# Feed-forward entries in a two-block kernel: both input parts in one matmul from the first row on, and inverse roots by Ln and Exp

## The diff under test

Rows 0 and 1 of the feed-forward halves take the form `mm2` as the others do, so their two turns on VectorE take the loop's order with two reductions. In `root` the inverse root is made on ScalarE alone, as exp(-0.5 ln(v)), with the set of tables that has both; `rsb` comes out ready for use, and VectorE's `root` with its reciprocals goes. In the first turn of a half ScalarE splits slab 5 ahead of the root instead of behind it. In the mixer, `xroot_ready` is raised as soon as `rsb` is there, and `rsc` follows by another Ln and Exp.

```diff
@@ -359,7 +359,7 @@
 
         xhi_done, xlo_done, xsq_ready, xss_ready = sem("xhi_done"), sem("xlo_done"), sem("xsq_ready"), sem("xss_ready")
         gate_joined, gate_scaled = sem("gate_joined"), sem("gate_scaled")
-        xss_done, xroot_ready, rsb_ready = sem("xss_done"), sem("xroot_ready"), sem("rsb_ready")
+        xss_done, xroot_ready = sem("xss_done"), sem("xroot_ready")
         ga_ready, up_ready, f_out = sem("ga_ready"), sem("up_ready"), sem("f_out")
         out_ready, last_out, tail_scaled, stored = sem("out_ready"), sem("last_out"), sem("tail_scaled"), sem("stored")
         spread_copied = sem("spread_copied")
@@ -648,21 +648,21 @@
                         square(j)
 
             def root(e, columns=False):
-                act.activation(warm[:, 1:2], warm[:, 0:1], ACT.Sqrt)
+                act.preload_act_table_set("natural_log_exp_and_others")
                 act.wait_ge(xss_done, e + 1)
-                last = act.activation(rsb, PS[:, 0, 0:T2], ACT.Sqrt, bias=eps_col, scale=1.0 / D)
+                step.step(act.activation(rsb, PS[:, 0, 0:T2], ACT.Ln, bias=eps_col, scale=1.0 / D))
+                act.activation(rsb, rsb, ACT.Exp, scale=-0.5).then_inc(xroot_ready, 1)
                 if columns:
-                    last = act.activation(rsc, PS[:, 1, 0:2], ACT.Sqrt, bias=eps_col, scale=1.0 / D)
-                last.then_inc(xroot_ready, 1)
+                    step.step(act.activation(rsc, PS[:, 1, 0:2], ACT.Ln, bias=eps_col, scale=1.0 / D))
+                    step.step(act.activation(rsc, rsc, ACT.Exp, scale=-0.5))
 
             def ffn(base, f0, e):
                 def turn(g, f, b, d, more=True):
                     if more:
                         split(g.at(LEAD))
+                        split(g.at(LEAD + 1))
                     if b == 0 and not d:
                         root(e)
-                    if more:
-                        split(g.at(LEAD + 1))
                     act.wait_ge(ga_ready, f + 1)
                     act.activation(sg[:, b, :], sg[:, b, :], ACT.Silu).then_inc(sg_ready, 1)
                     if d and more:
@@ -715,7 +715,6 @@
 
                 split(base.at(LEAD))
                 root(e, True)
-                act.preload_act_table_set("natural_log_exp_and_others")
                 for k in range(1, 4):
                     split(base.at(k + LEAD))
                 act.wait_ge(f_out, lay * 4 + 4)
@@ -1210,42 +1209,28 @@
                 low(6)
                 low(7)
 
-            def root(e, columns=False):
-                dve.wait_ge(xroot_ready, e + 1)
-                if columns:
-                    dve.reciprocal(rsc, rsc)
-                dve.reciprocal(rsb, rsb).then_inc(rsb_ready, 1)
-                dve.wait_ge(rsb_ready, e + 1)
-
             def ffn(base, f0, e):
                 def joined(bank):
 
                     return PS[:, bank, :].rearrange("p (two t) -> p t two", two=2)
 
-                def turn(g, f, b, d, wide=False, more=True):
+                def turn(g, f, b, d, more=True):
                     entry = b == 0 and not d
                     if more:
                         split(g.at(LEAD))
-                    if entry:
-                        root(e)
-                    elif more:
+                    if more and not entry:
                         split(g.at(LEAD + 1))
                     dve.wait_ge(w_used, g.n + 1)
-                    if wide:
-                        v = f + 1 - 2 * (f0 // FF + 1)
-                        dve.tensor_reduce(sg[:, b, :], joined(4 + b), AX_X, ALU.add).then_inc(gate_joined, 1)
-                        dve.wait_ge(gate_joined, v)
-                        dve.tensor_tensor(sg[:, b, :], sg[:, b, :], rsb, ALU.mult).then_inc(ga_ready, 1)
-                        dve.wait_ge(sg_ready, f + 1)
-                        dve.tensor_tensor(sg[:, b, :], sg[:, b, :], rsb, ALU.mult).then_inc(gate_scaled, 1)
-                        dve.wait_ge(w_used, g.n + 2)
-                        dve.tensor_reduce(hf[:, b, :], joined(6 + b), AX_X, ALU.add).then_inc(up_ready, 1)
-                        dve.wait_ge(gate_scaled, v)
-                    else:
-                        dve.tensor_tensor(sg[:, b, :], PS[:, 4 + b, 0:T2], rsb, ALU.mult).then_inc(ga_ready, 1)
-                        dve.wait_ge(w_used, g.n + 2)
-                        dve.tensor_tensor(hf[:, b, :], PS[:, 6 + b, 0:T2], rsb, ALU.mult).then_inc(up_ready, 1)
-                        dve.wait_ge(sg_ready, f + 1)
+                    dve.tensor_reduce(sg[:, b, :], joined(4 + b), AX_X, ALU.add).then_inc(gate_joined, 1)
+                    dve.wait_ge(gate_joined, f + 1)
+                    if entry:
+                        dve.wait_ge(xroot_ready, e + 1)
+                    dve.tensor_tensor(sg[:, b, :], sg[:, b, :], rsb, ALU.mult).then_inc(ga_ready, 1)
+                    dve.wait_ge(sg_ready, f + 1)
+                    dve.tensor_tensor(sg[:, b, :], sg[:, b, :], rsb, ALU.mult).then_inc(gate_scaled, 1)
+                    dve.wait_ge(w_used, g.n + 2)
+                    dve.tensor_reduce(hf[:, b, :], joined(6 + b), AX_X, ALU.add).then_inc(up_ready, 1)
+                    dve.wait_ge(gate_scaled, f + 1)
                     dve.wait_ge(up_ready, f + 1)
                     dve.tensor_tensor(hf[:, b, :], hf[:, b, :], sg[:, b, :], ALU.mult).then_inc(hf_ready, 1)
                     if d and more:
@@ -1261,9 +1246,9 @@
                 with dve.Fori(0, FF // 2 - 1 - ends) as i:
                     for b in range(2):
                         g = base.at(ffn_g(2 + b))
-                        turn(Slab(g.turn + i, g.slot), f0 + i * 2 + 2 + b, b, True, True)
+                        turn(Slab(g.turn + i, g.slot), f0 + i * 2 + 2 + b, b, True)
                 for f in range(FF - 2, FF) if ends else ():
-                    turn(base.at(ffn_g(f)), f0 + f, f % 2, True, True, f < FF - 1)
+                    turn(base.at(ffn_g(f)), f0 + f, f % 2, True, f < FF - 1)
                 if f0 + FF < 2 * LAYERS * FF:
                     split(base.at(FFN_SLABS - 1 + LEAD))
 
@@ -1280,7 +1265,7 @@
                     dve.tensor_tensor(nL[:, c, 0:T2], zf[:, c, 0:T2], f32(nH[:, c, 0:T2]), ALU.subtract).then_inc(zlo_ready, 1)
 
                 split(base.at(LEAD))
-                root(e, True)
+                dve.wait_ge(xroot_ready, e + 1)
                 for h in range(4):
                     dve.wait_ge(w_used, base.at(h).n + 1)
                     dve.tensor_tensor(heads(fz, h), tiled(PS[:, 4 + h, 0:T2]), tiled(rsb), ALU.mult).then_inc(f_out, 1)
@@ -2140,6 +2125,8 @@
                 slabs = [base.at(i) for i in range(4)]
 
                 def chunk(i, k):
+                    if not columns:
+                        return mm2(banks[i], slabs[i], k, k == 0, k == DC - 1)
                     return mm3(PS[:, banks[i], 0:T2], slabs[i], k, zH[:, k, 0:T2], zL[:, k, 0:T2], k == 0, k == DC - 1)
 
                 pe.wait_ge(lo_ready, slabs[3].n + 1)
```

## The computation

```python
for l in range(DEPTH):                     # DEPTH = 2
    x = x + 0.5 * swiglu(rmsnorm(x, ffn1_norm[l]), ffn1_w_gate[l], ffn1_w_up[l], ffn1_w_down[l])
    h = rmsnorm(x, mix_norm[l])
    x = x + hybrid_mixer(h, w_in[l], ...)
    x = x + 0.5 * swiglu(rmsnorm(x, ffn2_norm[l]), ffn2_w_gate[l], ffn2_w_up[l], ffn2_w_down[l])
return rmsnorm(x, final_norm)
```

## The kernel as it stood

| | |
|---|---|
| median of 3 runs | 1564.13 us (1563.82 to 1564.41) |
| the profiled execution | 1566.56 us |
| its span | 1564.8 us |
| TensorE busy, of the span | 1546.2 us, 99% |
| VectorE busy | 1206.4 us, 77% |
| ScalarE busy | 893.3 us, 57% |
| TensorE's granted clock, mean | 0.996 of full speed |

### Profiler output for the unedited kernel

How to read it: one execution, slowest core, us unless ns; L and a number is a source line. 1 busy time by engine, 2 the same in 40 slices (tenths; PEclk the granted TensorE clock), 3 DMA queues, 4 the chain that set the end, 5 groups by cost and what they waited for, 6 DMA issues and landing times.

```text
span 1564.8 us, 29395 instructions
## 1 busy us (share of the span) xinstructions
PE 1546.2 (99%) x10965; PEld 1440.8 (92%) x10965; DVE 1206.4 (77%) x1876; ACT 893.3 (57%) x1412; POOL 56.1 (4%) x70
## 2 busy tenths in 40 slices
PE   8999999999999999999999999999999999999998
PEld 8888889999889999999999999999999999999997
DVE  5666676778778877898778877888778787788775
ACT  6656565687785444487646444464445865454443
POOL 0000000000001000004000000000000030000000
PEclk9999999999999999999999999999999999999999
DMA  6553225465444656555564666556555654656552
GB/s 223 153 155 105 70 68 152 159 195 182 156 141 152 203 185 199 179 157 177 149 197 156 204 185 199 178 176 200 182 190 161 193 159 149 202 164 209 179 186 81
DMA packets 74289, 262.45 MB, mean 168 GB/s; under 512 B 8480, under 2 KB 10400, under 8 KB 74208
## 3 DMA queue, kind: packets, MB, share of 16 engines
q1 hardware_dynamic: 68064, 244.37, 50.0%
q0 software_dynamic: 3824, 14.05, 2.7%
q10 hardware_dynamic: 2320, 2.91, 0.7%
HBM read 258.16 MB, written 1.05 MB: 166 GB/s over the span
## 4 chain that ended last, share of the span: by engine, by line
PE 91%; ACT 3%; DVE 3%; issue 1%; ACTq 1%; DMA 1%; SPq 0%; DVEq 0%
PE PS L1801 19%; PE PS L1793 16%; PE PS L1795 16%; PE PS L1794 16%; PE PS L1802 10%; PE PS L2083 3%; PE PS L2014 1%; PE PS L2101 1%; ACT w_hi L592 1%; PE PS L2253 1%; PE PS L2004 1%; DMA raw<-stream 1%; PE PS L1993 1%; PE PS L1990 1%; PE PS L1991 1%
## 5 line engine op out<-in xcount | busy, mean ns | idle before, releaser
L1117 DVE TENSOR_TENSOR w_lo<-raw,w_hi 128x1024 fp32r<-128x1024 f32 x462 | 565.9, 1234 | 98.3 <-ACT w_hi L592 92.9
L592 ACT ACTIVATE w_hi<-raw 128x1024 fp32r<-128x1024 f32 x462 | 485.6, 1053 | 78.5 <-DMA raw<-stream 32.8
L1801 PE MATMUL PS<-Y,w_hi 128*128 128x512 f32 x1280 | 450.4, 393 | 0.0
L1793 PE MATMUL PS<-Y,w_hi 128*128 128x256 f32 (+1 forms) x1468 | 430.1, 293 | 4.7 <-DVE Y L1132 1.7
L1795 PE MATMUL PS<-Y,w_lo 128*128 128x256 f32 (+1 forms) x1468 | 417.4, 284 | 0.0
L1794 PE MATMUL PS<-Y,w_hi 128*128 128x256 f32 (+1 forms) x1468 | 417.1, 284 | 0.0
L1802 PE MATMUL PS<-Y,w_lo 128*128 128x256 f32 x1280 | 359.1, 281 | 0.0
L1793 PEld LDWEIGHTS PS<-Y,w_hi 128*128 128x128 f32 x1468 | 277.5, 189 | 11.6 <-issue 5.4
L1801 PEld LDWEIGHTS PS<-Y,w_hi 128*128 128x128 f32 x1280 | 240.4, 188 | 51.4
L1794 PEld LDWEIGHTS PS<-Y,w_hi 128*128 128x128 f32 x1468 | 277.0, 189 | 1.9 <-issue 0.5
L1795 PEld LDWEIGHTS PS<-Y,w_lo 128*128 128x128 f32 x1468 | 277.5, 189 | 0.0
(11 more groups left out here) (335 smaller groups left out, 1602.9 us busy)
## 6 DMA issues: line engine op xcount, KB each, us to landing
raw<-stream SPq DMA_DIRECT2D x462, 512.0 KB, 4.2
work<-stream POOLq DMA_DIRECT2D x24, 512.0 KB, 4.5
work<-work ACTq DMA_DIRECT2D x10, 136.0 KB, 3.4
out<-zf SPq DMA_DIRECT2D x3, 256.0 KB, 3.1
work<-work ACTq DMA_DIRECT2D x20, 34.0 KB, 2.6
X<-x ACTq DMA_DIRECT2D x2, 272.0 KB, 4.3
X<-x SPq DMA_DIRECT2D x2, 272.0 KB, 4.0
work<-rope SPq DMA_DIRECT2D x1, 544.0 KB, 8.1
```

Source lines behind the costliest of these rows:

```text
L592: act.activation(w_hi[:, s.slot, :], raw[:, s.slot % RAW, :], ACT.Copy).then_inc(hi_ready, 1)
L1117: dve.tensor_tensor(w_lo[:, s.slot, :], raw[:, s.slot % RAW, :], f32(w_hi[:, s.slot, :]), ALU.subtract).then_inc(lo_ready, 1)
L1793: pe.matmul(to, wh, xh, start=start, stop=False, skip_group_check=True)
L1801: pe.matmul(both, wh, Y[:, :, k, 0:T2], start=start, stop=False, skip_group_check=True)
```

## A guess before measuring

TensorE was taken to bound the kernel, with `hL` only just ahead of it at feed-forward entries. Losses of 0.53 + 3 x 0.94 = 3.35 us on 1564.13 gave 1567.5 us, range 1565.5 to 1569.5.

## Timing with the edit

The kernel needs nearly the same time, 0.20% more.

| | before | after |
|---|---|---|
| median of 20 runs each | 1564.47 us (1562.53 to 1566.93) | 1567.82 us (1565.69 to 1570.50) |
| ratio | | 1.0020, 95% interval 1.0014 to 1.0027 |
| span of the profiled execution | 1564.8 us | 1568.7 us |
| matmuls on TensorE | 10965 | 10837 |

The change makes the kernel 3.35 us slower; 3.35 us was forecast. The interval, 0.14% to 0.27% or 2.2 to 4.2 us, does not reach zero.

A forecast was written before the change was run, and what follows sets the result against it.

The forecast's parts named there:

- The margin: Second feed-forward entry: `hL` is 0.44 us ahead of TensorE's first `down`, the whole margin the change works inside.
- The root: Feed-forward entries: Silu not brought forward; the reciprocal's 1.75 us on VectorE is taken on ScalarE by split and load.
- Behind Silu: VectorE's first turn at an entry: `hL` begins 2.50 us behind Silu, against 1.36 before.
- The hand-over: From `hL` to `down` at entries: first matmul 0.57 us later, next step 0.19 where 0.12 is the pace.
- Part 1's 0.5 us: TensorE's 128 entry chunks, two matmuls for three: 0.004 us saved each, 0.5 in all, only where TensorE does not wait.
- the first rival: At the entries `hL` is still in time, so only the cheaper chunks count: 1563.6 us, not slower; chance 0.09.
- The second turn: Turn after each entry: nothing lost, 0.5 us left; up to 0.5 per entry if a slab lands late, chance 0.13.
- The mixers: Mixer stages: reciprocals and a load leave, four small activations come; nothing taken, gain at most 0.02 us.

The follow-up runs named there:

- before_two_more: Kernel before plus two idle VectorE operations behind Silu in the first turn of each half; 1566.56 us, ratio 1.0014.
- after_one_more: Changed kernel plus one idle VectorE operation behind Silu in the first turn of each half; 1569.26 us.
- root_only: Kernel before with only Ln and Exp, the early split and the mixers' new root, rows 0 and 1 as before; 1564.65 us, ratio 0.9995.
- split_late: Changed kernel, but ScalarE splits slab 5 behind Silu instead of ahead of the root; 1565.39 us.
- wide_only: Changed kernel with the old root (square root and reciprocal, old ScalarE order), leaving only the wide form of rows 0 and 1; 1571.32 us, ratio 1.0044.
- up_sum_first: up_first_split_late, but only the up reduction stands ahead of Silu, and the gate takes the inverse root behind it; 1564.77 us, ratio 0.9999.
- up_first: Changed kernel, but in each half's first two turns up is reduced and multiplied by the inverse root before the wait for Silu; 1564.38 us, ratio 0.9999.
- up_first_split_late: Changed kernel with up reduced and multiplied ahead of the wait for Silu, and slab 5 split behind Silu; 895.45 us between two trace points, 895.17 before.

## Review

### Why the prediction was right, by its steps

**The margin.** `hL` 0.44 us ahead of TensorE at an entry was said to be all that matters. before_two_more and after_one_more bear it out from both sides: beyond the margin, TensorE pays nearly all of what is put in front of `hL`.

**The root.** Split to Silu was worked out as 5.53 us and is 5.54. That the reciprocal gives nothing back is shown by root_only, 895.16 against 895.17. As split_late shows, it is the split moved ahead of the root, with the table load, that takes it, as the prediction said. What the prediction did not price was the root's worth to the wide form: wide_only shows that without Ln and Exp the loss would have been near 6.5 us.

**Behind Silu.** 2.50 us was worked out from the loop's steps, 2.48 measured.

**The hand-over.** TensorE's waits, 0.36 us at the first entry and 0.73 to 0.76 at the others, came out somewhat under the 0.5 and 0.8 to 0.9 of the prediction. From the start of `hL` to the first matmul it is 0.48 us (843.16 to 843.64), not the 0.57 of the last turn, and the next step loses 0.11 instead of 0.07. So an entry loses 0.90, the first 0.49, where 0.94 and 0.53 were forecast: 3.2 against 3.35 us.

**Part 1's 0.5 us.** The term was not in the sum, but it was the price of the first rival, and its size was right. From the first chunk to `down` up_sum_first takes 841.73 - 830.02 = 11.71 us at the second entry, where the kernel before takes 842.37 - 830.52 = 11.85; over the four entries it is 0.12 to 0.14 us less each, 0.5 in all. In the changed kernel only the half ahead of the sums shows, 5.68 us (831.01 to 836.69) against 5.74, as sixteen chunks at 0.004 us make it; the rest goes into the wait. What the prediction lacked is the condition: `hL` has to be early enough for the weight load, not only for the matmul, or the slow step takes the gain back. up_first and up_first_split_late were both expected to keep the 0.5, and did not. In the measure of the table, which begins behind the first entry's first sixteen chunks, up_sum_first comes to 0.4 us, if its late slab is left out.

**The second turn.** The forecast took nothing and left 0.5 us as the price per entry if a slab lands 0.9 us late. In the profiled execution that happened behind one of four entries: the slab came 6.19 us behind the first split (843.51 to 849.70) against 4.96, 1.23 late, and 0.43 us were lost. So the condition and the price held, and the zero in the sum did not. The same happened in up_sum_first, whose entries were on time, so it is the slab and not the order. In these two that slab was under way for 4.8 us, in the nine others for 3.4 to 4.2, and none of those lost anything there.

**The mixers.** First mixer: 0.53 behind at its start and 0.49 at its end. Second: 0.28 us lost behind the late slab, where the prediction took nothing. It is not the mixers' new root, which root_only has too. In all eight kernels with the wide form that slab was under way for 4.2 to 5.0 us, each time with a packet of instruction fetch on queue 8 beside it; in `before`, root_only and before_two_more it took 3.6 to 3.8 us, and there is no such packet. Where it took 4.9 or 5.0 (the change, wide_only, after_one_more) TensorE lost 0.25 to 0.33 us, elsewhere less than 0.1. So in these traces, one of each kernel, the wide form goes with a slower transfer in the mixer; that the fetch is what slows it is argued from this agreement and not shown, as no run moves the fetch alone.

Of the forecast's 3.35 us, then, 3.2 are shown at the entries; that the medians differ by exactly 3.35 is partly chance, as the profiled execution has 0.7 us more from the second turn and the second mixer, two terms that the forecast put at nothing. One sum of the prediction is off without effect: 0.15 us less or more at each of four hand-overs gives 1566.9 to 1568.1, not 1566.8 to 1568.2.

### What to carry to other kernels

Before moving work from a fast to a slow form because TensorE does the same in fewer instructions, look at who consumes the bank at the seam: here 128 matmuls fewer were worth 0.13 us an entry, and a product and a reduction more behind Silu lost 0.9, seven times that. Where an engine waits for another's result, put in front of the wait whatever does not need it; moving the reduction and product of up ahead of Silu gave the whole loss back. And a shorter root was worth nothing here with a split moved ahead of it and a table load behind it: follow the chain to the instruction that ends last, not to the one that got faster.

### What the runs showed of the hardware

A matmul whose input is just in time still loses. In up_first the load of weights waited 0.20 us for `hL`, the matmul not at all, and the next step took 0.22 us; in up_sum_first the load stood 0.11 us ahead of the matmul (841.62, 841.73), and the step took 0.12. The list of matmul waits does not show this; the row of the weight load does.

The same slab of 512 KB, issued 116.21 us behind the second mixer's sums in every one of the eleven kernels to within 0.01, was under way for 3.6 to 5.0 us: a kernel that waits for a transfer can lose time without any change in when it asks for it.

The first block, whose code is the same in all these kernels, reached the first entry's sums between 482.2 and 484.2 us, so that a difference below 2 us in the second block is read better between two points of one trace than from whole executions.
